# Mixer modulation per channel tile, and the first key projections tile by tile, in a hybrid DeltaNet block on eight cores

## The chip, the cores and the metric

The kernel is one decoder block on all 8 cores of one Trainium2 chip. Every core computes its own 128 of the 1024 tokens, and repeats for itself what all tokens before them need. The metric is the time in microseconds of the slowest core. Differences under about 2% are counted as no change.

## The reference, cut to what matters

```python
cond = silu(c)
mod = cond @ w_ada + b_ada                     # six vectors of D_MODEL = 1024
sh_m, sc_m, gt_m, sh_f, sc_f, gt_f = split(mod, 6)
hn = rms_norm(h, norm_mix_gain) * (1 + sc_m) + sh_m
proj = hn @ w_in                               # 1024 x 3340, all float32
u, qkv, z, b, a = split(proj)                  # b and a: 6 columns each, one per head
y_pool = pool_mixer(u)
y_gdn = gated_deltanet_mixer(qkv, z, b, a)     # causal conv of width 4, chunked delta rule
h = h + gt_m * (concat(y_pool, y_gdn) @ w_out)
hn = modulate(rms_norm(h, norm_ffn_gain), sh_f, sc_f)
h = h + gt_f * ffn(hn)
out = rms_norm(h, norm_final_gain)
```

## The kernel before, in words

Each engine has its own program, written out by hand in order; semaphores join them. The 1024 channels of x are KT = 8 tiles of 128 channels on the partitions, with 1024 tokens along the free axis, so one tile is 128x1024. Float32 products are made exact by splitting both factors in a rounded part (`hi`, ScalarE copy) and a rest (`lo`, a subtraction), with three matmuls for each product: lo by hi, hi by lo, hi by hi.

**Start.** SyncE's queue issues the small rows (c, gains, biases, conv weights, into `rows_t`), the eight tiles of x (into `hn_f`), then 16 pieces of `w_ada` for the mixer (`ada_mw`, four buffers), each 128 rows by 1024 columns. ScalarE squares every tile of x into eight buffers `xsq` (L745), VectorE adds them to one (L962), TensorE sums over partitions (L1458), VectorE scales (L985), GpSimd takes the root (L624), TensorE spreads it over the partitions (L1463) and ScalarE copies it to `rstd_row` (L748). GpSimd multiplies six tiles of x with it (L629) and VectorE two (L992).

**Modulation.** VectorE multiplies each piece of `w_ada` with its element of silu(c) and adds it up over the channels (`ada_mixer`, L974 and L978): eight pieces for the scale, eight for the shift, each 1024 columns wide. TensorE sums over partitions (L1473), and VectorE makes `gcol` and `mcol` of it (L997 to L1002). Then, for every tile, VectorE modulates (L1007), ScalarE makes `hn_hi` (L765), and `hn_lo` comes from VectorE for even tiles (L1011) and from GpSimd for odd ones (L672).

**Projection.** `STREAM` is the order of the weight blocks of 128 columns: kv 0, ba, q 0, q 1, kv 1, q 2, kv 2, u 0 and so on, 27 in all. Blocks kv (keys and values) and ba take all 1024 tokens, q, u and z only the last 128 and a few before them. ba is loaded as 128 columns of which 12 are wanted. A block goes through one of WS = 3 buffers: a DMA on SyncE (`w_load`, L495), which waits until the block three places before has been multiplied; ScalarE's `w_hi` (L752); GpSimd's `w_lo` (L634); then TensorE: `window_project` (L1486, 48 matmuls of 512 columns) or `small_project` (L1505, 24). Before kv 0 TensorE runs nine matmuls of `keep_clock` (L1447). Only kv 0 waits for `hn_lo` tile by tile. After every kv block VectorE does the conv (L1025 to L1037), ScalarE silu and square (L769, L772), TensorE the key norms (L1513). The remaining modulation vectors are summed by VectorE in between (`ada_piece`, L1099 and L1103, 32 pieces, with a buffer each from SyncE's queue), and their sums are made in `gate_half` (L1533) and `ffn_columns` (L1541) on TensorE.

**After it** come the chunked delta rule, the output projection and the feed-forward part, which the change leaves alone.

Of the kernel before, what the change touches and what calls it, by code (L numbers as in the profile page):

```python
# [21 lines left out]
P = 128  # L22
# [74 lines left out]
def build_program():  # L97
# [10 lines left out]
    w_ada = dram("w_ada", [D, 6 * D])  # L108
    b_ada = dram("b_ada", [1, 6 * D])
# [90 lines left out]
    ada_mw = [at(f"ada_mw{s}", ROWS + 4 * KB * s, [D]) for s in range(AM)]  # L200
    ada_macc = [at(f"ada_macc{i}", KV0 + 36 * KB + 4 * KB * i, [D]) for i in range(2)]
# [3 lines left out]
    rstd_row = at("rstd_row", KV0 + 32 * KB, [SEQ])  # L205
    xsq = [at(f"xsq{k}", KV0 + 4 * KB * k, [SEQ]) for k in range(KT)]
# [8 lines left out]
    ada_acc = at("ada_acc", ADA + 12 * KB, [D])  # L215
    hn_hi = at("hn_hi", H0, [KT, SEQ], F32R)
# [74 lines left out]
    with ctx:  # L291
# [1618 lines left out]
```

## Time and profile before

| what | value |
|---|---|
| median of 3 runs | 664.59 us (664.47 to 693.14) |
| profiled execution | span 663.7 us, core 4, the slowest |
| spans of the eight cores | 643.6 to 663.7 us |
| busy share PE / PEld / DVE / ACT / POOL | 82 / 65 / 61 / 31 / 38% |
| read from memory | 84.88 MB, 129 GB/s over the span |

The span runs from the first to the last instruction of the core. PE is TensorE's matmuls, PEld its weight loads, DVE VectorE, ACT ScalarE, POOL GpSimd, SP SyncE's queue. A lower case q behind an engine's name is its queue or sequencer. PEclk is the TensorE clock that was granted, as a part of full speed.

### The profile page before, as it was taken

To read this page: it belongs to the slowest core of one execution; us is meant where nothing else is said; L and a number is where in the kernel's file an instruction comes from. 1 tells how busy PE (TensorE), PEld (TensorE's weight loads), DVE (VectorE), ACT (ScalarE), POOL (GpSimd) and SP (SyncE) were. 2 spreads that over 40 slices of the span, in tenths; PEclk is the share of its full clock that TensorE was granted. 3 is DMA by queue.
4 is the path that set the end of the run, shared out by engine and by line. 5 is a ranking of instruction groups with operands and counts; after the bars stand their busy time and mean duration, and the time that the engine had idled before them with its cause. 6 is when DMAs were issued, how large, how long until landed. Compare 5 with 4: busy or idle time off the path is not lost.

```text
span 663.7 us, 15004 instructions; the slowest of 8 cores (643.6 to 663.7 us)
## 1 busy us (share of the span) xinstructions
PE 544.7 (82%) x6126; PEld 430.6 (65%) x6126; DVE 405.2 (61%) x585; ACT 205.4 (31%) x301; POOL 253.2 (38%) x138
## 2 busy tenths in 40 slices
PE   0412788998999999999789999989869588999983
PEld 0312467887888888878457666767657236877762
DVE  2787946756767687676444637637434526966742
ACT  4101313213322132125122123151024106657750
POOL 8583454212122454258063033040005500635482
PEclk9965999797989899889965989999879898999998
DMA  7976004433334355623000000000165166699920
GB/s 225 306 213 266 18 33 128 159 128 100 119 121 156 108 171 181 192 90 107 4 3 1 4 4 2 4 4 2 29 230 176 62 254 223 191 326 343 377 107 32
DMA packets 19383, 86.36 MB, mean 130 GB/s; under 512 B 2228, under 2 KB 2804, under 8 KB 15092
## 3 DMA queue, kind: packets, MB, share of 16 engines
q1 hardware_dynamic: 18660, 84.16, 37.6%
q8 instruction: 49, 0.80, 0.5%
q10 hardware_dynamic: 432, 1.18, 0.4%
q14 instruction: 18, 0.15, 0.1%
q0 software_dynamic: 224, 0.08, 0.1%
HBM read 84.88 MB, written 0.52 MB: 129 GB/s over the span
## 4 chain that ended last, share of the span: by engine, by line
PE 59%; DVE 11%; issue 10%; DMA 8%; ACT 5%; POOL 4%; SPq 1%; DVEq 0%; ACTq 0%; POOLq 0%
PE ps L1486 18%; PE ps L1660 9%; PE ps L1615 8%; PE ps L1447 6%; PE ps L1505 5%; PE ps L1822 4%; DMA w_raw<-w_in 3%; DVE ada_macc L978 3%; DMA g_raw<-w_gu 2%; POOL d_lo L711 2%; PE ps L1781 2%; PE ps L1621 2%; DMA hn_f<-x_t 2%; DMA ada_mw<-w_ada 2%; PE ps L1842 2%
## 5 line engine op out<-in xcount | busy, mean ns | idle before, releaser
L634 POOL TENSOR_TENSOR w_lo<-w_raw,w_hi 128x1024 fp32r<-128x1024 f32 x27 | 67.0, 2482 | 128.0 <-ACT w_hi L752 128.0
L711 POOL TENSOR_TENSOR d_lo<-d_raw,d_hi 128x2048 fp32r<-128x2048 f32 x11 | 56.6, 5156 | 113.9 <-ACT d_hi L843 113.9
L1486 PE MATMUL ps<-hn_hi,w_lo 128*128 128x512 f32 x208 | 71.4, 426 | 11.3 <-DVE hn_lo L1011 4.5
L752 ACT ACTIVATE w_hi<-w_raw 128x1024 fp32r<-128x1024 f32 x27 | 28.6, 1059 | 166.7 <-DMA w_raw<-w_in 166.7
L1397 DVE TENSOR_TENSOR g_lo<-g_raw,g_hi 128x2048 fp32r<-128x2048 f32 x20 | 58.4, 2938 | 19.7 <-ACT g_hi L838 19.7
L1486 PE MATMUL ps<-hn_lo,w_hi 128*128 128x512 f32 x208 | 68.4, 412 | 0.0
L1486 PE MATMUL ps<-hn_hi,w_hi 128*128 128x512 f32 x208 | 66.8, 403 | 0.0
L1103 DVE SCALAR_TENSOR_TENSOR ada_acc<-ada_w,cols,ada_acc 128x1024 f32<-128x1024 f32 x28 | 57.2, 2043 | 7.7 <-DMA ada_w<-w_ada 4.8
L1447 PE MATMUL ps<-ones,tri 128*128 128x512 bf16 x189 | 56.7, 418 | 4.5 <-ACT Um L874 4.0
L1486 PEld LDWEIGHTS ps<-hn_hi,w_lo 128*128 128x128 f32 x208 | 40.4, 202 | 24.8 <-issue 17.5
L1037 DVE SCALAR_TENSOR_TENSOR acc<-ps,cols,acc 128x1023 f32<-128x1023 f32 (+2 forms) x36 | 46.1, 1281 | 3.8
L1486 PEld LDWEIGHTS ps<-hn_lo,w_hi 128*128 128x128 f32 x208 | 41.8, 201 | 9.4
L1486 PEld LDWEIGHTS ps<-hn_hi,w_hi 128*128 128x128 f32 x208 | 41.3, 199 | 9.4
L862 ACT ACTIVATE Xq<-ps 128x192 f32<-128x192 f32 x40 | 13.2, 330 | 108.8 <-PE ps L1660 108.8
L838 ACT ACTIVATE g_hi<-g_raw 128x2048 fp32r<-128x2048 f32 x20 | 37.9, 1915 | 20.5 <-DMA g_raw<-w_gu 20.5
L649 POOL TENSOR_TENSOR slg_hi<-tri,gl_hi 128x768 fp32r<-128x768 f32 x8 | 11.7, 1468 | 75.3 <-PE ps L1557 69.0
L1822 PE MATMUL ps<-g_lo,h2n_hi 128*128 128x512 f32 x88 | 35.4, 402 | 3.8 <-DVE h2n_lo L1391 2.6
L1660 PE MATMUL ps<-Xq,Uq 32*32 32x32 f32 x1632 | 26.4, 200 | 13.5 <-issue 13.1
L1660 PEld LDWEIGHTS ps<-Tq,NA 32*32 32x32 f32 x1728 | 21.7, 110 | 24.1 <-issue 24.1
L1822 PE MATMUL ps<-g_hi,h2n_hi 128*128 128x512 f32 x88 | 34.8, 396 | 0.0
L1822 PE MATMUL ps<-g_hi,h2n_lo 128*128 128x512 f32 x88 | 34.8, 395 | 0.0
L1660 PEld LDWEIGHTS ps<-Xq,Uq 32*32 32x32 f32 x1632 | 22.2, 111 | 19.4 <-issue 18.5
(245 smaller groups left out, 1146.3 us busy)
## 6 DMA issues: line engine op xcount, KB each, us to landing
g_raw<-w_gu SPq DMA_DIRECT2D x22, 1024.0 KB, 10.4
ada_w<-w_ada SPq DMA_DIRECT2D x32, 512.0 KB, 5.3
w_raw<-w_in SPq DMA_DIRECT2D x27, 512.0 KB, 4.0
d_raw<-w_down SPq DMA_DIRECT2D x11, 1024.0 KB, 7.0
ada_mw<-w_ada SPq DMA_DIRECT2D x16, 512.0 KB, 5.4
hn_f<-x_t SPq DMA_DIRECT2D x8, 512.0 KB, 8.6
wo<-w_out SPq DMA_DIRECT2D x1, 4096.0 KB, 16.8
gate_m<-b_ada ACTq DMA_DIRECT2D x1, 512.0 KB, 4.9
```

What stands on the lines that cost most here:

```text
L634: g.tensor_tensor(w_lo[t % WS][:, :, :], w_raw[t % WS][:, :, :], w_hi[t % WS][:, :, :].bitcast(F32), ALU.subtract).then_inc(s_wlo, 1)
L711: g.tensor_tensor(d_lo[j % DS][:, :, :], d_raw[j % DS][:, :, :], d_hi[j % DS][:, :, :].bitcast(F32), ALU.subtract).then_inc(s_dlo, 1)
L838: a.activation(g_hi[h % GS][:, :, :], g_raw[h % GS][:, :, :], ACT.Copy).then_inc(s_ghi, 1)
L1037: last = v.scalar_tensor_tensor(out=dst[:, back:SEQ], in0=src[:, 0:SEQ - back], scalar=conv_col(j, HEADS + n), in1=dst[:, back:SEQ], op0=A ...
L1103: v.scalar_tensor_tensor(out=ada_acc[:, :], in0=ada_w[q % AW][:, :], scalar=ccol, in1=ada_acc[:, :], op0=ALU.mult, op1=ALU.add).then_inc(s ...
L1397: v.tensor_tensor(g_lo[h % GS][:, :, :], g_raw[h % GS][:, :, :], g_hi[h % GS][:, :, :].bitcast(F32), ALU.subtract).then_inc(s_glo, 1)
L1447: t_.matmul(ps[:, b, :], tri[:, :].bitcast(BF16)[:, 0:P], ones[:, :].bitcast(BF16).unsqueeze(1).to_broadcast([P, 2, 2 * P]), start=True, s ...
L1486: last = t_.matmul(ps[:, bank + b, :], w[t % WS][:, k, :], h[:, k, b * HALF:(b + 1) * HALF], start=(k == 0 and i == 0), stop=(k == KT - 1 ...
L1505: last = t_.matmul(ps[:, small_bank(item), 0:SEQ - lo], *ops, start=(k == 0 and j == 0), stop=(k == KT - 1 and j == 2))
L1615: last = t_.matmul(ps[:, b, n * P:(n + 1) * P], lhs(h), rhs(h), start=True, stop=True)
L1660: return t_.matmul(ps[row:row + size, b, col:col + size], lhs, rhs, start=True, stop=True)
L1822: last = t_.matmul(ps[:, 2 + j % 3, :], h[:, k, :], w[g % GS][:, n, :], start=(k == 0 and i == 0), stop=(k == KT - 1 and i == 2))
```

## The change

The mixer's part of `w_ada` is laid out anew on the host, outside of the timed kernel: `w_adam[j]` holds for output tile j the 128 scale columns and the 128 shift columns of all eight input tiles (1 MB in one DMA). The sum for tile j is then eight VectorE instructions on 256 columns, so that tile j's scale and shift are known while those of j + 1 are summed. x's squares are summed by TensorE straight into PSUM, tile by tile, from two buffers. VectorE normalises tiles 0 to 5 and GpSimd 6 and 7 (before: GpSimd 0 to 5, VectorE 6 and 7). ScalarE modulates and makes `hn_hi`. `hn_lo` of tile 0 comes from VectorE and of tiles 1 to 7 from GpSimd. TensorE multiplies each tile, as it appears, with kv 0, kv 1 and ba at once. ba is loaded as 32 columns (`w_ba`), and a stationary operand of 64 columns (lo and hi side by side, then hi and lo) gives both halves of the product, which the later transposition adds up. `STREAM` is kv 0, kv 1, q 0, q 1, q 2, kv 2 and so on, 26 blocks; the three weight buffers are turned by one place. The small rows are issued from ScalarE's queue, and `keep_clock(0, 9)` is gone. Core of the diff:

```diff
-for _n in range(NKV):
-    STREAM += [("kv", _n)] + ([("ba", 0)] if _n == 0 else []) + SMALL_AFTER[_n]
+STREAM = [("kv", 0), ("kv", 1)] + SMALL_AFTER[0] + SMALL_AFTER[1]
+for _n in range(2, NKV):
+    STREAM += [("kv", _n)] + SMALL_AFTER[_n]
...
 # SyncE (the small rows are now issued by ScalarE)
+            ada_mixer_load(0)          # each waits for s_macc, KT * (j - AM + 1), from j = 4
+            w_load(0)
+            sy.dma_start(wba_raw[...], w_ba).then_inc(s_bald, 16)
+            w_load(1)
+            for j in range(1, 5):
+                ada_mixer_load(j)
+            w_load(2)
+            for j in range(5, KT):
+                ada_mixer_load(j)
...
 # GpSimd, after the root
             w_lo_sub(0)
+            pool.wait_ge(s_bahi, 1)
+            for i in (0, 2):
+                g.tensor_tensor(wba[:, :, quarter(i)], wba_raw[:, :, :], ..., ALU.subtract)
+            w_lo_sub(1)
+            pool.wait_ge(s_rrc, 1)
+            for k in range(XN_POOL, KT):
+                g.tensor_tensor(hn_f[:, k, :], hn_f[:, k, :], rstd_row[:, :], ALU.mult)...
+            for k in range(1, KT):
+                hn_lo_sub(k)
...
 # ScalarE
+            for k in range(KT):
+                act.wait_ge(s_mod, k + 1)
+                ...
+                ch.link(a.activation(hn_f[:, k, :], hn_f[:, k, :], ACT.Identity,
+                                     scale=gcol[:, k:k + 1], bias=mcol[:, k:k + 1]))
+                a.activation(hn_hi[:, k, :], hn_f[:, k, :], ACT.Copy).then_inc(s_hhi, 1)
+                if k == 3:
+                    w_hi_copy(2)
...
 # VectorE
+            dve.wait_ge(s_xss, 1)
+            v.tensor_scalar(xms[:, :], ps[:, 0, 0:NCH], 1.0 / D, EPS, ALU.mult, ALU.add)...
+            for j in range(KT):
+                dve.wait_ge(s_adam[j % AM], 16 * (j // AM + 1))
+                for r in range(KT):
+                    ...   # r = 0: tensor_scalar; else wait for the one before, then
+                        last = v.scalar_tensor_tensor(out=macc[:, :], in0=ada_mw[j % AM][:, r, :],
+                                                      scalar=ccol, in1=macc[:, :], ...)
+                    if r == 2 and j:
+                        mixer_columns(j - 1)
+                if j < XN_POOL:
+                    x_normalise(j)
+                if j == 1:
+                    ...   # hn_lo of tile 0, after s_hhi
+            mixer_columns(KT - 1)
...
 # TensorE
+            for k in range(KT):
+                pe.wait_ge(s_xsq, k + 1)
+                for cc in range(NCH):
+                    last = t_.matmul(ps[:, 0, cc:cc + 1], xsq[k % 2][:, cc * P:(cc + 1) * P],
+                                     ones[:, 0:1], start=(k == 0 and cc == 0), ...)
...
+            mixer_sums(0)              # two matmuls over partitions, after s_macc
+            for k in range(KT):
+                if k + 1 < KT:
+                    mixer_sums(k + 1)
+                ...   # wait for hn_lo of tile k
+                ...   # ba: 4 matmuls of 64 stationary and 512 moving columns
+                for n in range(2):
+                    for i, (w, h) in enumerate(((w_lo, hn_hi), (w_hi, hn_lo), (w_hi, hn_hi))):
+                        for b in range(2):
+                            last = t_.matmul(ps[:, 2 * n + b, :], w[n][:, k, :], ...)
...
-            keep_clock(0, 9)
             for n in range(NKV):
                 if n >= 2:
                     pe.wait_ge(s_conv, n - 1)
-                window_project(("kv", n), 2 * (n % 2))
-                if n == 0:
-                    window_project(("ba", 0), 6)
+                    window_project(("kv", n), 2 * (n % 2))
```

## Rows read from the trace of the kernel before

**Rows 1.** The chain of waits, start to kv 2: start us, us, what.

```profile
6.46 11.88 DMA hn_f<-x_t
...
89.64 11.18 PE ps L1486 x48
...
107.99 11.14 PE ps L1486 x48
119.14 1.68 PE ps L1513 x16
120.81 2.89 PE ps L1505 x24
123.71 0.99 PE ps L1589 x8
124.70 13.66 PE ps L1486 x48
```

**Rows 2.** Busy time by stretch: length, PE, PEld, DVE, ACT, POOL, PEclk, DMA, GB/s.

```profile
5.00:22.00 17.00, 0.33 (x1) 0.04 (x1) 8.67 (x8) 9.95 (x10) 14.56 (x21) 1.00 1.00 307
...
38.00:61.00 23.00, 0.00 (x0) 0.00 (x0) 22.26 (x9) 3.17 (x3) 18.14 (x6) 0.50 0.70 243
...
125.00:300.00 175.00, 171.27 (x843) 145.74 (x842) 125.53 (x141) 45.65 (x55) 61.91 (x27) 0.89 0.43 138
```

**Rows 3.** Instructions in order of time, the first 40 us: start, us, [idle before].

```profile
5.44 0.29 DVE L957 COPY cols<-ps 128x128 f32<-128x128 f32 x1 [5.44 <-PE ps L1453]
5.82 1.28 ACT L741 ACT_TABLE_LOAD   x1 [5.82 <-DVE cols L957]
...
22.39 3.54 PE L1458 MATMUL ps<-ones,xsq 128*128 128x1 f32 x16 [17.06 <-DVE xsq L962]
30.08 3.76 PE L1463 MATMUL ps<-ident,rst 128*128 128x128 f32 x16 [4.15 <-POOL rst L624]
35.21 1.92 PE L1473 MATMUL ps<-ones,ada_macc 128*128 128x1 f32 x16 [1.38 <-DVE ada_macc L978]
```

**Rows 4.** VectorE by shape: count, busy us, mean ns, idle before.

```profile
L962 DVE TENSOR_TENSOR xsq<-xsq,xsq 128x1024 f32<-128x1024 f32 x7 | 8.6, 1231 | 7.9 <-ACT xsq L745 7.7 <-DVE xsq L962 0.2
...
L1271 DVE TENSOR_TENSOR NA<-ps,Em 128x384 f32<-128x384 f32 x16 | 8.6, 555 | 3.6 <-PE ps L1615 2.2 <-DVE Uq L1266 1.0 <-POOL Em L667 0.2
...
L1403 DVE TENSOR_TENSOR hid<-sg,ps 128x256 f32<-128x256 f32 x11 | 4.6, 414 | 6.9 <-ACT sg L848 6.9
...
L1220 DVE SCALAR_TENSOR_TENSOR y<-ps,pstat,psc_row 128x256 f32<-128x256 f32 x1 | 0.5, 484 | 0.2 <-DVE fcol L1123 0.2
```

**Rows 5.** VectorE in order of time, 20 to 90 us and 519 us: start, us.

```profile
23.96 4.06 DVE L978 SCALAR_TENSOR_TENSOR ada_macc<-ada_mw,cols,ada_macc 128x1024 f32<-128x1024 f32 x3 [1.05 <-DMA ada_mw<-w_ada]
...
38.22 12.88 DVE L978 SCALAR_TENSOR_TENSOR ada_macc<-ada_mw,cols,ada_macc 128x1024 f32<-128x1024 f32 x4 [0.23 <-DVE ada_macc L974]
...
519.53 1.76 DVE L1357 TENSOR_TENSOR oc<-oc,rnorm 128x6 f32<-128x6 f32 x1 [1.57 <-POOL oc L724]
```

**Rows 6.** GpSimd in order of time, the same stretches: start, us.

```profile
35.10 18.20 POOL L629 TENSOR_TENSOR hn_f<-hn_f,rstd_row 128x1024 f32<-128x1024 f32 x6 [5.16 <-ACT rstd_row L748]
...
84.67 2.49 POOL L672 TENSOR_TENSOR hn_lo<-hn_f,hn_hi 128x1024 fp32r<-128x1024 f32 x1 [2.79 <-ACT hn_hi L765]
...
519.38 1.89 POOL L719 CAST g_hi<-g_raw 128x2048 fp32r<-128x2048 f32 x1
```

**Rows 7.** SyncE's queue, ScalarE and GpSimd, 89 to 125 us: start, us, [idle before].

```profile
88.98 17.53 SPq L495 DMA_DIRECT2D w_raw<-w_in  x4
...
92.61 1.06 ACT L752 ACTIVATE w_hi<-w_raw 128x1024 fp32r<-128x1024 f32 x1 [8.08 <-DMA w_raw<-w_in]
...
93.81 2.40 POOL L634 TENSOR_TENSOR w_lo<-w_raw,w_hi 128x1024 fp32r<-128x1024 f32 x1 [1.96 <-ACT w_hi L752]
...
113.43 1.06 ACT L772 ACTIVATE acc<-kv 128x1024 f32<-128x1024 f32 x1
```

**Rows 8.** VectorE at the third conv, with its idle time before.

```profile
138.83 0.19 DVE L1025 TENSOR_TENSOR ps<-ps,mask 128x21 f32<-128x21 f32 x1 [4.75 <-PE ps L1486]
```

More of the change, by code:

```diff
@@ L624, in _, with hn_lo_sub @@
             g.tensor_tensor(rst[:, :], xms[:, :], mhalf[:, 0:NCH], ALU.pow).then_inc(s_rst, 1)
-            pool.wait_ge(s_rrc, 1)
-            for k in range(XN_POOL):
-                g.tensor_tensor(hn_f[:, k, :], hn_f[:, k, :], rstd_row[:, :],
-                                ALU.mult).then_inc(s_xn_p, 1)
+            def hn_lo_sub(k):
+                pool.wait_ge(s_hhi, k + 1)
+                g.tensor_tensor(hn_lo[:, k, :], hn_f[:, k, :], hn_hi[:, k, :].bitcast(F32),
+                                ALU.subtract).then_inc(s_hlo[1], 1)
             def w_lo_sub(t):
@@ L762, in _ @@
             act.dma_start(cnt[:, :, :], pool_cnt).then_inc(s_rowb, 16)
-            for k in range(KT):
-                act.wait_ge(s_hf, k + 1)
-                a.activation(hn_hi[:, k, :], hn_f[:, k, :], ACT.Copy).then_inc(s_hhi, 1)
             def kv_act(n):
@@ L1466, in _, with mixer_sums @@
             last.then_inc(s_rrow, 1)
[L1468 to L1473 removed]
+            def mixer_sums(j):
+                pe.wait_ge(s_macc, KT * (j + 1))
+                if j == 0:
+                    pe.wait_ge(s_rrc, 1)
+                else:
+                    pe.wait_ge(s_mod, j - 1)
+                for n in range(2):
+                    last = t_.matmul(ps[:, 6 + j % 2, n:n + 1], ada_macc[j % 2][:, n * P:(n + 1) * P],
                                      ones[:, 0:1], start=True, stop=True)
                 last.then_inc(s_mcols, 1)
+            mixer_sums(0)
+            for k in range(KT):
+                if k + 1 < KT:
+                    mixer_sums(k + 1)
+                if k == 0:
+                    pe.wait_ge(s_hlo[0], 1)
+                    pe.wait_ge(s_wlo, 2)
+                else:
+                    pe.wait_ge(s_hlo[1], k)
+                for b in range(2):
+                    r = slice(b * HALF, (b + 1) * HALF)
+                    for i, h in enumerate((hn_lo, hn_hi)):
+                        first = BA_ROWS * (1 - i)
+                        last = t_.matmul(ps[0:2 * BA_ROWS, 4 + b, :],
+                                         wba[:, k, first:first + 2 * BA_ROWS], h[:, k, r],
+                                         start=(k == 0 and i == 0), stop=(k == KT - 1 and i == 1))
+                if k == KT - 1:
+                    last.then_inc(s_bap, 1)
+                for n in range(2):
+                    for i, (w, h) in enumerate(((w_lo, hn_hi), (w_hi, hn_lo), (w_hi, hn_hi))):
+                        for b in range(2):
+                            last = t_.matmul(ps[:, 2 * n + b, :], w[n][:, k, :],
+                                             h[:, k, b * HALF:(b + 1) * HALF],
+                                             start=(k == 0 and i == 0),
+                                             stop=(k == KT - 1 and i == 2))
+                    if k == KT - 1:
+                        last.then_inc(s_proj, 1)
             def window_project(item, bank):
@@ L1875 @@
     w_in_t = np.stack([k_tiles(win[:, f:f + P]) for f in first])
+    wa = np.asarray(w_ada)[0].reshape(KT, P, 6 * D)
+    w_adam = np.stack([laid(np.concatenate(
+        [wa[:, :, D + j * P:D + (j + 1) * P], wa[:, :, j * P:(j + 1) * P]], axis=2)
+        .transpose(1, 0, 2).reshape(P, -1)) for j in range(KT)])
     wgu = np.asarray(w_gate_up)[0]
```

215 lines of the change are left out of this document (100 added, 115 removed).

## The prediction, as it was made before the result was known

> **What bounds the kernel now.** I read three views in this order. The chain of waits shows the order of limits: until 18.4 us the DMA of x, then VectorE, ScalarE and GpSimd in turn on `w_ada` and the tiles, and from 89.6 us on TensorE almost alone [rows 1]. The busy times by stretch say the same: from 38 to 61 us TensorE does nothing, its clock is at 0.50, and VectorE is busy 22.26 of 23 us; from 125 to 300 us TensorE is busy 171.27 of 175 us [rows 2]. So the change works on the part before 125 us, and whatever it moves the start of kv 2 by (124.70 us) is carried by a TensorE-bound stretch to the end. I therefore forecast that one moment. Third, VectorE against GpSimd: in that stretch four sums of VectorE took 12.88 us, 3.2 each, where three took 4.06 us before GpSimd began, 1.29 each with 0.1 between; GpSimd's six took 18.20 [rows 5, 6]. The two take turns.
>
> **What goes from TensorE.** ba (11.18 us) and kv 1 (11.14 us) leave the stretch after kv 0, and the wait for weights between them goes too [rows 1]. Before, kv 0 ended at 89.0 and kv 2 began 35.7 us later. This is the whole gain; the rest of the sum is what the new start costs.
>
> **When VectorE can begin.** It now waits for the sums of squares before its first sum; before, it had added four pieces by then. The small rows are issued from ScalarE's queue beside x and land under its load: I take the columns at 6.8 us, 1 us later than before. ScalarE then loads its table (1.28) and squares the first tile (1.06) by 9.6 us [rows 3, 7]. TensorE now runs a group of 16 for each of the eight tiles. Such a group took 3.54 us after long idleness and 1.92 us after two other groups had run [rows 3]. The slow figure is the clock's lower level of 1.2 GHz, the fast one 2.4. I take two cold and six warm ones, with 0.1 between: 2 x 3.64 + 6 x 2.02 = 19.4, so 29.0; ScalarE's 1.06 us squares and x's arrival (18.4, and some 2 us earlier now) hide behind it. With the tiny xms I let VectorE's sums begin at 28.5, as the second group may warm up inside. All warm would be 25.8, all cold 38.7. The loads are no limit: x and the first 1 MB block are there by 22 us at the 307 GB/s that the chip already moved then [rows 2], and each later block has over 6 us.
>
> **VectorE's own work.** A sum is now 256 wide. Nearest rows: 0.484 us for this operation at 256 from PSUM, 0.414 for a two-operand one; from 384 wide it is 0.555 and from 1024 it is 1.231 [rows 4]. I take 0.48, with 0.10 between as now [rows 5]. A block is one scalar multiplication (0.43 with its gap) and seven sums of 0.58: 4.49; eight blocks 35.9. Six normalisations of 1.23 + 0.1 make 8.0, `hn_lo` of tile 0 1.3, seven pairs of column instructions on one element each 3.5 (two of about 0.16 with gaps). Sum 48.7. Ends of the one unknown, 56 sums: at 0.414 it is 3.9 less, at 0.555 4.2 more.
>
> **What GpSimd takes from it.** A VectorE instruction of 6 elements, begun 0.15 us after a cast of GpSimd of 1.89, took 1.76, that is until that cast's end [rows 5, 6]. So what is lost is the length of GpSimd's instruction, not a share of VectorE's. Against wide instructions VectorE's price was 3.2 - 1.3 = 1.9. Shortening VectorE's instruction does not shorten this. The rule behind it is in the Trainium skill, "SBUF — State Buffer", Terms: the shared port pair is locked exclusively for a full instruction and the loser blocks. The trace agrees, with 1.76 of 1.89; if the two shared the port at half speed each, GpSimd's 24 us would cost 12 and not 20.9. Within VectorE's chain GpSimd issues `w_lo` 0 and 1, the normalisation of tiles 6 and 7, and `hn_lo` 1 to 6: ten instructions of 2.4 to 2.5 us [rows 6]. At 1.95 that is 19.5, at 1.6 (gaps used fully) 16, at 2.25 22.5. The two short subtractions for ba cost 0.7 each. Together 20.9.
>
> **The last tile.** VectorE ends at 28.5 + 48.7 + 20.9 = 98.1. Each tile period is about 8.3 us, against which the other engines' work is short: ScalarE 2.2, GpSimd 2.5, TensorE 16 matmuls at 11.18/48 = 0.233, 3.7 us. So two projections and ba are hidden, all but the last tile's. After VectorE's end: the partition sums 0.6, columns 0.5, modulate and `hn_hi` 2.3, `hn_lo` 2.5, then ba and kv 0 of tile 7 2.3, with waits 0.3: kv 0 is complete at 106.6, kv 1 at 108.0. Before, kv 0 was complete at 89.0, where the next weight load starts [rows 7]. The new start is 17.6 us longer.
>
> **From there to kv 2.** Three weight blocks are held until this moment, only the third (q 0) is ready. Before, the load of the next block was hidden under ba; that cover is gone. q 0 ends at +4.2 (1.4 for the end of kv 1, 2.8 of its own [rows 1]). q 1 needs a load that starts at +0: 3.6 to ScalarE's copy, 1.1 for it, 2.4 for GpSimd [rows 7], 2.8 of its own, so it ends by +10.2. The longer branch is ScalarE's order: the silu of kv 0 stands behind the copy of kv 2's weights, whose load waits for q 0. It is +4.2, load 3.6, copy 1.1, silu and square 2.2 [rows 7], key norms 1.7, q 2 2.9, transpositions 1.0 [rows 1]: kv 2 begins at +16.8 instead of +35.7. Then 106.6 + 16.8 = 123.4.
>
> **TensorE's clock.** With bursts of 4 us in 8.3 TensorE idles 4 us between tiles. An idle of 4.15 us stood between two groups that both ran at the slow rate [rows 3], and `keep_clock` is gone. If the last burst is partly at 1.2 GHz, kv 0's end comes 0 to 5 us later (twice 2.3, and tile 6's burst running into it). I take 1.5: 124.9 against 124.7.
>
> **Behind kv 2.** VectorE has then conv 1, q 2 and the ba scalars still to do, about 5.5 us more than before at the same point, but it idled 4.75 us before its third conv [rows 8]. I take 0.3, with 0 and 5 as ends. Sum: +0.5 us on the profiled execution of 663.7 us. The median of the runs is 0.9 above that span, and I add the same: 665.
>
> **Rivals.** *Cold start to end (slower).* The place is TensorE before and in the tile loop. If all eight groups of squares run at 3.54, VectorE's begin moves by 10.2; if the last bursts are wholly at 1.2 GHz, another 3.5 beyond what I took: 665 + 13.7 = 679. It decides when more than six of the eight groups take over 3 us. For it: both first groups were cold at 22 and 30 us. Against it: the third was warm after only 7.3 us of work. *Backlog (slower, but under 2%).* VectorE's extra work delays the first `gate_half`, where TensorE already waited for it: +5, 670. *No lock loss (faster).* If the short instructions slip between GpSimd's at small cost, 20.9 falls to about 5, and the time is 649. It decides below 0.7 us of loss for an instruction; the 6-element row speaks against it. With sums of 0.414 and a loss of 1.6 it would be 665 - 3.9 - 3.5 = 658, in the forecast's range. *The tiles do not appear one by one.* That the projection only starts after the last tile would need `hn_lo` to wait for all; each wait in the diff is for one tile, so this has no more than 2%, and gives 665 + 26.
>
> **How the numbers follow.** Forecast, 658 to 672, with 665 the likeliest: 0.76, including the backlog. Cold case and worse 0.12, the lock case 0.12. The range adds the bounds of the sums (-3.9 to +4.2), of the lock (-3.5 to +3), of the start (-2.7 to +10) and of the clock and backlog (-2 to +8). Not all at once: low 655, high 677. What 2% tells from no change is 13.3 us, 651.3 and 677.9: faster 0.12, same 0.76, slower 0.12.
>
> **What would show it.** Right: VectorE's sums begin near 28.5 us; a block takes 4.5 us free and 6.5 with one GpSimd instruction in it, and one sum in it takes over 2 us; kv 0 and kv 1 end within 2 us of each other near 107; kv 2 begins near 125; TensorE has a wait of some 3 us before q 1 and before the key norms. Wrong: a first sum after 35 us or before 25, tile periods under 7 us, waits of VectorE for blocks of `w_ada` (a load that I call hidden), or a kv 2 well off 125 us with the end not moved by the same amount.

## The result, and the profile after

The changed kernel takes **680.6 us** (median of 4 runs, 677.49 to 693.39) against 665.2 us for the kernel before in the same comparison (median of 4 runs, 664.47 to 693.14): ratio 1.0212, 95% interval 1.0167 to 1.0258. It is slower, and outside of the range of the prediction, 655 to 677; the interval leaves open whether by more than the 2% that count as a change. Some executions of every kernel are some per cent longer, with the cores of one die at a lower clock: the ratios leave them out, the median times do not. The profiled execution has a span of 678.1 us on core 5, the slowest (661.5 to 678.1 over the cores).

**The start.** TensorE of the changed kernel, core 5, in order of time: start, us, line, operands, count, [idle before]. These correspond to [rows 3].

```profile
13.52 0.45 PE L1473 MATMUL ps<-ident,rows_t 128*128 128x128 f32 x1 [13.52 <-DMA rows_t<-conv_w]
17.05 27.44 PE L1479 MATMUL ps<-ones,xsq 128*128 128x1 f32 x128 [3.08 <-ACT xsq L768]
46.82 3.75 PE L1485 MATMUL ps<-ident,rst 128*128 128x128 f32 x16 [2.33 <-POOL rst L626]
...
114.42 0.42 PE L1514 MATMUL ps<-hn_lo,wba 128*64 128x512 f32 x1 [0.28 <-POOL hn_lo L631]
...
117.64 0.61 PE L1522 MATMUL ps<-hn_hi,w_hi 128*128 128x512 f32 x2
...
124.81 0.45 PE L1557 MATMUL ps<-hn_hi,w_lo 128*128 128x132 f32 x1 [3.92 <-POOL w_lo L636]
...
129.96 3.51 PE L1565 MATMUL ps<-ones,acc 128*128 128x1 f32 x16
...
142.18 1.22 PE L1536 MATMUL ps<-hn_hi,w_lo 128*128 128x512 f32 x2
```

The first line waits for the small rows until 13.52 us; the columns, one instruction later, were at 5.44 us before. The second is the eight groups of squares as one unbroken piece: 128 matmuls in 27.44 us, 3.43 for each group of 16, with no gap between them. On all eight cores the piece lasts 27.43 or 27.44 us. The end of kv 0 and kv 1 is quick (0.61 for two matmuls). Then comes the wait of 3.92 us, and behind it everything is at half speed: the norms take 3.51 us (1.68 before, [rows 1]), and a pair of wide matmuls 1.22.

VectorE of the same core, the same columns:

```profile
44.60 0.17 DVE L992 TENSOR_SCALAR xms<-ps 128x8 f32<-128x8 f32 x1 [29.91 <-PE ps L1479]
...
45.23 8.36 DVE L1021 SCALAR_TENSOR_TENSOR ada_macc<-ada_mw,cols,ada_macc 128x256 f32<-128x256 f32 x7
53.51 3.36 DVE L1005 TENSOR_TENSOR hn_f<-hn_f,rstd_row 128x1024 f32<-128x1024 f32 x1
...
65.64 0.35 DVE L1017 TENSOR_SCALAR ada_macc<-ada_mw,cols 128x256 f32<-128x256 f32 x1
...
67.41 2.83 DVE L1021 SCALAR_TENSOR_TENSOR ada_macc<-ada_mw,cols,ada_macc 128x256 f32<-128x256 f32 x5
70.16 1.22 DVE L1005 TENSOR_TENSOR hn_f<-hn_f,rstd_row 128x1024 f32<-128x1024 f32 x1
71.29 2.46 DVE L1017 TENSOR_SCALAR ada_macc<-ada_mw,cols 128x256 f32<-128x256 f32 x1
...
79.04 2.43 DVE L1017 TENSOR_SCALAR ada_macc<-ada_mw,cols 128x256 f32<-128x256 f32 x1
...
105.02 2.83 DVE L1021 SCALAR_TENSOR_TENSOR ada_macc<-ada_mw,cols,ada_macc 128x256 f32<-128x256 f32 x5
...
117.01 0.19 DVE L1045 TENSOR_TENSOR ps<-ps,mask 128x21 f32<-128x21 f32 x1 [7.80 <-PE ps L1522]
...
155.63 0.19 DVE L1045 TENSOR_TENSOR ps<-ps,mask 128x21 f32<-128x21 f32 x1 [5.02 <-PE ps L1536]
```

It waits 29.91 us, until 44.60. The sum of one tile without GpSimd, from 65.64 to the next instruction at 70.16, is 4.52 us; a whole tile with a normalisation, 71.29 to 79.04, is 7.75. In each such tile the first multiplication takes 2.4 us instead of 0.35: it stands behind `hn_lo` on GpSimd, whose rows on the same core are these:

```profile
53.27 5.80 POOL L679 TENSOR_TENSOR hn_f<-hn_f,rstd_row 128x1024 f32<-128x1024 f32 x2
70.18 3.42 POOL L631 TENSOR_TENSOR hn_lo<-hn_f,hn_hi 128x1024 fp32r<-128x1024 f32 x1 [11.11 <-ACT hn_hi L789]
101.09 2.37 POOL L631 TENSOR_TENSOR hn_lo<-hn_f,hn_hi 128x1024 fp32r<-128x1024 f32 x1 [4.32 <-ACT hn_hi L789]
```

The last line of VectorE's rows, the third conv, was at 138.83 before [rows 8]: 16.8 us later on the slowest core.

SyncE's queue and ScalarE, from the end of kv 0:

```profile
116.97 4.32 SPq L490 DMA_DIRECT2D w_raw<-w_in  x3
...
121.12 1.06 ACT L772 ACTIVATE w_hi<-w_raw 128x1024 fp32r<-128x1024 f32 x1 [4.46 <-DMA w_raw<-w_in]
```

Busy time by stretch, columns as in [rows 2]:

```profile
22.00:30.00 8.00, 8.00 (x39) 8.00 (x39) 0.00 (x0) 2.11 (x2) 0.00 (x0) 1.00 1.00 330
...
118.00:121.00 3.00, 2.89 (x26) 2.71 (x24) 2.79 (x3) 0.00 (x0) 0.00 (x0) 1.00 0.80 240
121.00:125.00 4.00, 0.19 (x1) 0.22 (x2) 3.18 (x7) 2.11 (x2) 2.37 (x2) 0.74 0.72 217
125.00:142.00 17.00, 17.00 (x80) 16.88 (x80) 10.50 (x15) 4.63 (x6) 5.07 (x3) 0.50 0.41 134
...
150.00:300.00 150.00, 147.30 (x752) 126.36 (x751) 104.44 (x119) 41.35 (x50) 51.78 (x21) 0.92 0.46 151
```

From 125 to 142 us TensorE is busy throughout at a granted clock of 0.50; from 150 on it is the bound as before, so most of what is lost until the third conv stays lost.

**Where the time went**, as medians over the eight cores of the profiled execution (us): "begin" is `xms`, after which VectorE's sums may start (before: the scaling of the whole sum of squares, with four pieces of `w_ada` already added), "kv 0" the start of the first conv, "third" the start of the third conv, which is the end of kv 2. The ratio is to the kernel before, with its 95% interval. The rows below the second are the experiments, e0 to e7 run on one chip and e8 to e11 on another; the ratio is always to the kernel before as it ran beside them. The moments and the span are those of one execution each. The changed kernel stands in the table twice: its median times, 680.6 and 675.96, are of two comparisons.

| kernel | columns | begin | kv 0 | third | third - kv 0 | span | median time | ratio |
|---|---|---|---|---|---|---|---|---|
| before | 5.7 | 29.5 | 90.9 | 141.0 | 50.1 | 653.8 | 665.2 | 1 |
| changed | 13.9 | 44.4 | 117.4 | 155.9 | 38.5 | 667.5 | 680.6 | 1.0212 [1.0167, 1.0258] |
| e0_again | 13.6 | 44.1 | 117.5 | 156.0 | 38.5 | 667.4 | 675.96 | 1.0178 [1.0130, 1.0227] |
| e1_rows_sync | 6.1 | 37.5 | 110.9 | 150.1 | 39.2 | 663.1 | 670.6 | 1.0150 [1.0106, 1.0194] |
| e2_vector_squares | 13.3 | 31.4 | 105.0 | 144.5 | 39.5 | 654.1 | 665.13 | 1.0068 [1.0041, 1.0095] |
| e3_clock_q1 | 13.0 | 43.5 | 116.3 | 153.8 | 37.5 | 666.2 | 680.99 | 1.0296 [1.0239, 1.0354] |
| e4_clock_sums | 13.4 | 52.0 | 124.7 | 163.4 | 38.7 | 679.8 | 683.23 | 1.0322 [1.0281, 1.0362] |
| e5_ab | 5.7 | 27.9 | 101.5 | 140.2 | 38.7 | 653.2 | 660.49 | 0.9938 [0.9902, 0.9973] |
| e6_lo_vector | 13.6 | 44.1 | 111.2 | 151.1 | 39.9 | 663.5 | 670.63 | 1.0116 [1.0075, 1.0157] |
| e7_fourth_buffer | 14.0 | 44.5 | 117.2 | 149.8 | 32.6 | 661.4 | 674.08 | 1.0162 [1.0077, 1.0246] |
| e8_all | 5.8 | 27.6 | 98.0 | 130.1 | 32.1 | 638.8 | 651.77 | 0.9865 [0.9780, 0.9949] |
| e9_kv1_after | 5.8 | 27.6 | 100.1 | 145.5 | 45.4 | 657.3 | 666.14 | 1.0069 [1.0032, 1.0105] |
| e10_before_rows | 13.5 | 31.7 | 93.3 | 144.9 | 51.6 | 659.3 | 664.37 | 1.0031 [0.9997, 1.0065] |
| e11_all_kv1_after | 5.9 | 27.6 | 94.6 | 140.2 | 45.6 | 655.8 | 661.27 | 0.9979 [0.9940, 1.0019] |

So the change won 11.6 us between kv 0 and the third conv (50.1 to 38.5) and lost 26.5 before it (90.9 to 117.4). The third conv is 14.9 later, the span 13.7, the median time 15.4.

### The profile page after: what moved, and what is told of

Same layout as the page of the kernel before. It is cut to its first block, busy times and chain, and to the rows that moved or that the text cites. A ratio compares the mean times of both kernels' runs of the same rounds, so it can differ in the third digit from the quotient of the medians.

```text
span 678.1 us, 15306 instructions; the slowest of 8 cores (661.5 to 678.1 us)
## 1 busy us (share of the span) xinstructions
PE 575.6 (85%) x6221; PEld 462.8 (68%) x6221; DVE 392.8 (58%) x633; ACT 214.7 (32%) x309; POOL 246.0 (36%) x138
## 4 chain that ended last, share of the span: by engine, by line
PE 59%; DVE 15%; issue 9%; ACT 6%; DMA 5%; POOL 4%; ACTq 0%; DVEq 0%; SPq 0%; POOLq 0%
PE ps L1536 14%; PE ps L1707 8%; PE ps L1662 7%; PE ps L1557 6%; PE ps L1467 6%; PE ps L1869 4%; PE ps L1479 4%; DVE ada_macc L1021 3%; DVE ada_macc L1017 2%; POOL d_lo L720 2%; DMA g_raw<-w_gu 2%; PE ps L1668 2%; DMA w_raw<-w_in 2%; PE ps L1828 2%; PE ps L1889 2%
## 5 line engine op out<-in xcount | busy, mean ns | idle before, releaser
L1417 DVE TENSOR_TENSOR g_lo<-g_raw,g_hi 128x2048 fp32r<-128x2048 f32 x20 | 55.4, 2796 | 21.5 <-ACT g_hi L867 21.5
L1467 PE MATMUL ps<-ones,tri 128*128 128x512 bf16 x180 | 54.5, 419 | 6.2 <-ACT Um L903 4.3
L1536 PE MATMUL ps<-hn_hi,w_lo 128*128 128x512 f32 x160 | 54.3, 422 | 0.9 <-POOL w_lo L636 0.9
L1536 PE MATMUL ps<-hn_lo,w_hi 128*128 128x512 f32 x160 | 51.7, 406 | 0.0
L1123 DVE SCALAR_TENSOR_TENSOR ada_acc<-ada_w,cols,ada_acc 128x1024 f32<-128x1024 f32 x28 | 46.8, 1672 | 7.3 <-DMA ada_w<-w_ada 4.9
L1536 PE MATMUL ps<-hn_hi,w_hi 128*128 128x512 f32 x160 | 50.8, 400 | 0.0
L891 ACT ACTIVATE Xq<-ps 128x192 f32<-128x192 f32 x40 | 13.3, 331 | 103.9 <-PE ps L1707 103.9
L1536 PEld LDWEIGHTS ps<-hn_hi,w_lo 128*128 128x128 f32 x160 | 31.3, 200 | 8.5 <-issue 2.6
L1536 PEld LDWEIGHTS ps<-hn_lo,w_hi 128*128 128x128 f32 x160 | 31.9, 199 | 7.2
L1536 PEld LDWEIGHTS ps<-hn_hi,w_hi 128*128 128x128 f32 x160 | 31.4, 196 | 6.9
L1707 PE MATMUL ps<-Xq,Uq 32*32 32x32 f32 x1632 | 25.8, 198 | 11.7 <-issue 11.2
L1021 DVE SCALAR_TENSOR_TENSOR ada_macc<-ada_mw,cols,ada_macc 128x256 f32<-128x256 f32 x56 | 31.4, 561 | 5.1
## 6 DMA issues: line engine op xcount, KB each, us to landing
ada_mw<-w_adam SPq DMA_DIRECT2D x8, 1024.0 KB, 11.7
```

The lines of the kernel that those rows point to most:

```text
L1021: last = v.scalar_tensor_tensor(out=macc[:, :], in0=ada_mw[j % AM][:, r, :], scalar=ccol, in1=macc[:, :], op0=ALU.mult, op1=ALU.add)
L1123: v.scalar_tensor_tensor(out=ada_acc[:, :], in0=ada_w[q % AW][:, :], scalar=ccol, in1=ada_acc[:, :], op0=ALU.mult, op1=ALU.add).then_inc(s ...
L1417: v.tensor_tensor(g_lo[h % GS][:, :, :], g_raw[h % GS][:, :, :], g_hi[h % GS][:, :, :].bitcast(F32), ALU.subtract).then_inc(s_glo, 1)
L1467: t_.matmul(ps[:, b, :], tri[:, :].bitcast(BF16)[:, 0:P], ones[:, :].bitcast(BF16).unsqueeze(1).to_broadcast([P, 2, 2 * P]), start=True, s ...
L1536: last = t_.matmul(ps[:, bank + b, :], w[t % WS][:, k, :], h[:, k, b * HALF:(b + 1) * HALF], start=(k == 0 and i == 0), stop=(k == KT - 1 ...
L1707: return t_.matmul(ps[row:row + size, b, col:col + size], lhs, rhs, start=True, stop=True)
```

## The experiments

**e0_again: the changed kernel once more**, as the mark for the others on its chip.

> The changed kernel itself, beside the others of this call on the same chip, as the level that they are measured from. Every theory: the ratio to the kernel before of the first measurement, 1.021 (1.017 to 1.026).

It gave 1.0178, in agreement with the first comparison, and the same moments to 0.3 us. The experiments below are read against it. The experiments e1 to e4 ran in another comparison on that chip, so ratios are compared, not times.

**e1_rows_sync: the small rows back on SyncE's queue**, ahead of x.

```diff
+            sy.dma_start(rows_t[CT_C:CT_C + KT, :], ...).then_inc(s_rows, 16)   # and the five others
             ...                      # SyncE: the tiles of x
-            act.dma_start(rows_t[CT_C:CT_C + KT, :], ...).then_inc(s_rows, 16)  # and the five others
```

> The changed kernel with the small rows issued from SyncE's queue ahead of x again, as before the change. Theory S (the start is serial: small rows, silu, squares, eight sums on TensorE, and only then VectorE's chain): the columns are there near 5.8 us instead of 14.1, VectorE's first sum over the mixer weights begins near 37 instead of 44.8, and the time falls by the same 8 us, from 680.6 to about 672. Rival R1 (the arrival of x and of the first weight blocks sets the start, since x is issued 2.3 us later): 0 to 3 us. Rival R2 (VectorE's chain waits for blocks of weights once it starts earlier): the first sum moves by 8 us, but kv 0 ends only 4 us earlier.

The columns come at 6.1 instead of 13.6 us, the begin and kv 0 are 6.6 earlier, the span 4.3, where 8 was expected. In time it can't be told from e0_again (the intervals 1.0106 to 1.0194 and 1.0130 to 1.0227 overlap). The groups of squares are as slow as ever, in an unbroken piece again. Slowest core, TensorE in order of time:

```profile
10.46 27.44 PE L1479 MATMUL ps<-ones,xsq 128*128 128x1 f32 x128 [4.75 <-ACT xsq L768]
```

In the changed kernel the six rows had been issued from ScalarE's queue by 4.2 us and still landed after 13 us, beside the x and `w_ada` loads on the other queue. I had allowed them 1 us.

**e2_vector_squares: VectorE adds the squares**, as the kernel before did, but in order of arrival, and TensorE sums once.

```diff
+            for k in range(1, KT):
+                dve.wait_ge(s_xsq, k + 1)
+                ...
+                v.tensor_tensor(rstd_row[:, :], xsq[0][:, :] if k == 1 else rstd_row[:, :],
+                                xsq[k % 2][:, :], ALU.add).then_inc(s_xqu, 1)
 # TensorE
-            for k in range(KT):
-                pe.wait_ge(s_xsq, k + 1)
-                ...                  # 16 matmuls for every tile
+            pe.wait_ge(s_xqu, KT - 1)
+            ...                      # the same 16 matmuls once, from rstd_row
```

> The changed kernel, but VectorE adds the squared tiles to one tile (in the buffer that later holds the root) and TensorE sums over partitions once, in one group of 16 instead of eight. Theory S: small rows still come at 13.5 us, ScalarE squares eight tiles without waiting by about 26, one slow group of 3.5 us, VectorE's first weight sum near 30.5 instead of 44.8; time 680.6 - 14 = 666 to 667. Rival R1 (TensorE's long run of sums kept its clock up for what followed, so that without it the next groups are slower): less than 10 us are won. Rival R3 (what follows is limited by the weight blocks or by the split weights, not by VectorE's begin): kv 0 ends less than 8 us earlier.

Begin 12.7 earlier, kv 0 12.5, span 13.3, and the ratio falls by 0.011, close to what theory S gave (begin near 30.5, 14 us). This is the largest single cost of the change: seven extra groups of one-column matmuls, each longer than a whole addition on VectorE (1.23).

**e3_clock_q1: the clock kept up over the wait before q 1** by 16 filler matmuls.

```diff
+                    if item == ("q", 1):
+                        keep_clock(7, 16)
```

> The changed kernel with 16 wide matmuls whose product nobody reads (as the kernel before had nine ahead of kv 0) between q 0 and q 1, where TensorE idled 3.92 us. Theory K (that wait let the clock fall to 0.50, and q 1, the key norms, q 2, the transposition and the first sixth of kv 2 ran at half speed from 124.8 to 146.6 us): q 1 takes 2.8 instead of 5.1, key norms 1.7 instead of 3.5, q 2 2.8 instead of 5.1, the transposition 1.9 or less instead of 3.6, kv 2 begins 8 to 9 us earlier and the time is 680.6 - 9 = 671 or 672. Rival (q 1, q 2 and kv 2 wait for ScalarE's and VectorE's chains behind conv 0 anyway): each group is short, but waits appear between them, and less than 4 us are won.

TensorE of core 5, the slowest, in order of time:

```profile
120.40 3.63 PE L1467 MATMUL ps<-ones,tri 128*128 128x512 bf16 x16
126.34 0.45 PE L1557 MATMUL ps<-hn_hi,w_lo 128*128 128x132 f32 x1 [2.31 <-POOL w_lo L636]
...
140.15 3.62 PE L1638 MATMUL ps<-ident_q,ba_t 64*128 64x32 f32 x16
```

and of core 1:

```profile
119.37 3.63 PE L1467 MATMUL ps<-ones,tri 128*128 128x512 bf16 x16
122.98 0.30 PE L1557 MATMUL ps<-hn_hi,w_lo 128*128 128x132 f32 x1
...
127.51 3.54 PE L1565 MATMUL ps<-ones,acc 128*128 128x1 f32 x16 [1.66 <-ACT acc L802]
```

On core 5 the wait outlived the fillers by 2.31 us and q 1 was slow (0.45 for one). On core 1 it was covered and q 1 was fast, but then came 1.66 us of waiting for the square of kv 0, and the norms took 3.54. On cores 3 and 4, where this wait was 1.30 and 0.82 us, the norms took 2.04 and 1.92. The stretch became 1.0 us shorter and the profiled span 1.2, not the 9 us expected. The ratio, 1.0296 (1.0239 to 1.0354), lies above e0_again's (1.0130 to 1.0227) but overlaps the first comparison's (1.0167 to 1.0258), and the median time, 680.99, is that of the first comparison: so whether the fillers cost time is open. That they won none is shown.

**e4_clock_sums: fillers ahead of the groups of squares**, nine before the first, two before each other one.

```diff
             for k in range(KT):
                 pe.wait_ge(s_xsq, k + 1)
+                pe.wait_ge(s_const, 2)
+                keep_clock(1, 9 if k == 0 else 2)
```

> The changed kernel with wide matmuls whose product nobody reads ahead of the eight sums of squares: nine before the first, two before each other. Theory K2 (the sums on one column take 3.42 us for a tile because TensorE runs at its lower clock all through them, though it is busy without a gap): with the wide ones in between the 16 take 1.9, a tile 2.4 to 2.6 with its two fillers, the last sum ends near 38 instead of 44.5, and the time is about 675. Rival (the 3.42 us are what a weight load of 128 columns in float32 and one moving column cost at any clock at this place): the sums end later by the fillers, 4 to 7 us, and the time is 685 or more.

Core 2, the slowest, TensorE in order of time, and then its stretches; last the first two rows of core 4:

```profile
16.57 3.70 PE L1467 MATMUL ps<-ones,tri 128*128 128x512 bf16 x9 [3.19 <-ACT xsq L768]
20.11 1.84 PE L1481 MATMUL ps<-ones,xsq 128*128 128x1 f32 x16
21.81 0.59 PE L1467 MATMUL ps<-ones,tri 128*128 128x512 bf16 x2
22.24 2.48 PE L1481 MATMUL ps<-ones,xsq 128*128 128x1 f32 x16
24.58 1.01 PE L1467 MATMUL ps<-ones,tri 128*128 128x512 bf16 x2
25.39 3.41 PE L1481 MATMUL ps<-ones,xsq 128*128 128x1 f32 x16
```

```profile
20.00:30.00 10.00, 10.00 (x60) 9.10 (x58) 0.00 (x0) 3.17 (x3) 0.00 (x0) 0.66 1.02 333
30.00:40.00 10.00, 10.00 (x46) 9.27 (x47) 0.00 (x0) 2.11 (x2) 0.00 (x0) 0.50 0.39 130
```

```profile
16.22 4.00 PE L1467 MATMUL ps<-ones,tri 128*128 128x512 bf16 x9 [3.19 <-ACT xsq L768]
20.01 3.41 PE L1481 MATMUL ps<-ones,xsq 128*128 128x1 f32 x16
```

On core 2 the clock is up behind the nine wide fillers: the first group takes 1.84 us. It then falls while the engine is busy 10.00 of 10 us: 2.48 for the second group, 3.41 for those that follow, and even two fillers take 1.01 instead of 0.59. So it is the clock that makes a group take 3.4 us, and not a price of the instruction at this place, as the rival had it. This was seen on three of the eight cores (0, 2 and 6; 1.84, 1.84 and 2.15 for the first group). On the other five, core 4 among them, the fillers took 4.00 and all groups 3.41 from the first on: there the nine did not bring the clock up at all. Nor did two wide ones before each group, on any core. The begin moved by 7.9 the wrong way, and the time is that of neither theory (675 and 685). Why the clock stays down, or falls, while TensorE is busy with these groups, the runs do not show.

**e5_ab: e1 and e2 together.**

> The changed kernel with both cures of its start: small rows from SyncE's queue ahead of x, and VectorE adding the squares with one group of sums on TensorE. Theory S (the two are in series): columns near 5.8, last square near 21, one slow group, VectorE's first weight sum near 26 to 27 instead of 44.8 (18 us earlier), kv 0 ends near 99, and the time is 5 us under that of the vector squares alone: ratio to before about 1.00, some 14 us under the changed kernel. Rival R2 (started so early, VectorE waits for the 1 MB weight blocks behind x): idle time of VectorE before its weight sums of 2 us or more, and kv 0 no earlier than 102.

The begin is 16.2 earlier than in e0_again, kv 0 16.0, the span 14.2: the two share some 3 us (6.6 + 12.7 = 19.3), as with early rows the additions follow x's arrival, which I take to be the reason. With the start undone the changed kernel is as fast as the kernel before: 0.6% under it (0.9938, upper end 0.9973), which is clear of the noise but far below 2%. VectorE had no wait for a block of `w_ada`, so the rival is out.

**e6_lo_vector: every `hn_lo` on VectorE**, none on GpSimd while VectorE sums.

```diff
 # GpSimd
-            for k in range(1, KT):
-                hn_lo_sub(k)
+            pool.wait_ge(s_mod, KT)
 # VectorE, in the loop over tiles
-                if j == 1:
-                    ...              # hn_lo of tile 0
+                if j:
+                    dve_hn_lo(j - 1)
```

> The changed kernel with hn_lo of all eight tiles on VectorE instead of tiles 1 to 7 on GpSimd; GpSimd does its next weight subtractions only after VectorE's last column. Theory L (an instruction of GpSimd stops VectorE for its whole length): six stops of 2.05 us go and seven subtractions of 1.33 come, so VectorE's chain is 3 us shorter although it does more work, and the last tile's hn_lo takes 1.2 instead of 2.4: kv 0 ends 4 us earlier, time 676 to 677 beside 680.6. Rival (the two engines share the port, so VectorE lost only a part): the chain is 5 us or more longer, time 685.

VectorE of core 3, the slowest, start and us:

```profile
71.63 1.22 DVE L1009 TENSOR_TENSOR hn_lo<-hn_f,hn_hi 128x1024 fp32r<-128x1024 f32 x1
72.76 0.35 DVE L1021 TENSOR_SCALAR ada_macc<-ada_mw,cols 128x256 f32<-128x256 f32 x1
...
79.54 0.35 DVE L1021 TENSOR_SCALAR ada_macc<-ada_mw,cols 128x256 f32<-128x256 f32 x1
```

VectorE does one more instruction per tile and the tile period falls from 7.75 to 6.78 us, because the multiplication behind it takes 0.35 again and not 2.4. kv 0 comes 6.3 earlier, more than the 4 expected.

**e7_fourth_buffer: a fourth weight buffer**, so that q 1 is loaded and split before kv 0 ends, and ScalarE's silu of kv 0 ahead of the copy of kv 2's weights. The loads of the two gate rows, whose place the buffer takes, wait for q 1.

```diff
+            w_load(3)                # SyncE, ahead of the last pieces
...
-                if k == 3:
-                    w_hi_copy(2)
+                if k in (3, 5):
+                    w_hi_copy(2 if k == 3 else 3)
...
+                    if n == 0 and t == 5:
+                        kv_act(0)
```

> The changed kernel with a fourth weight buffer, used once: q 1's block is loaded and split before the last tile, q 2's and kv 2's loads start when kv 0 and kv 1 end, ScalarE does the silu and square of kv 0 before it copies kv 2's block, and the two gate rows are loaded after q 1. Theory W (what the changed kernel loses after kv 0 is the refilling of three buffers that all come free at once, and the half clock that follows the wait): q 1 follows q 0 without a wait, TensorE idles under 2 us in one piece, kv 2 begins 13 to 15 us after kv 0's end instead of 25.2, time 680.6 - 10 = 670 to 671. Rival V (VectorE's backlog of conv 0, conv 1 and weight pieces is the limit): kv 2 begins earlier but the gain is lost in waits before kv 3 or the first gate half; under 4 us are won.

Core 2, TensorE in order of time:

```profile
126.12 1.92 PE L1582 MATMUL ps<-ones,acc 128*128 128x1 f32 x16 [1.62 <-ACT acc L811]
...
132.71 3.62 PE L1653 MATMUL ps<-ident_q,ba_t 64*128 64x32 f32 x16
136.26 1.22 PE L1553 MATMUL ps<-hn_hi,w_lo 128*128 128x512 f32 x2
```

q 0 and q 1 run without a wait; kv 0 to the third conv is 5.9 shorter, the span 6.0. kv 2 begins 19.3 us after kv 0's end (median of the cores, 24.9 in the changed kernel) and not the 13 to 15 expected, and in time it can't be told from e0_again (the intervals overlap). On core 2 the norms were still fast behind a wait of 1.62 us, and the clock fell in q 2: from 128 to 136.3 us it was 0.53 though TensorE was busy throughout, and the transposition and the begin of kv 2 stayed slow. On the other cores, after a wait of 1.62 to 2.03 us, the norms took 2.13 to 3.33 us.

**e8_all: e1, e2, e6 and e7 together.**

> Both cures of the start, hn_lo on VectorE, and the fourth weight buffer together, on the changed kernel. If the four terms are separate stretches of one path (theories S, L and W), they add: from the ratio 0.994 of the first two, hn_lo takes 0.006 to 0.007 and the buffer 0.003 to 0.010 more, so a ratio of 0.980 to 0.985 to the kernel before, about 650 us. Rival V (VectorE's backlog after kv 0 is the real limit): it stays at 0.987 or above, with VectorE busy without a gap between kv 0's end and the first gate half.

**651.77 us, ratio 0.9865 (0.9780 to 0.9949)**: faster than the kernel before, by 1.35%, which may or may not reach the 2%. kv 0 is at 98.0, the third conv at 130.1, 10.9 earlier than in the kernel before, and the profiled span is 15.0 shorter. The four terms were expected to add to 0.980 to 0.985; the interval holds both that and the rival's 0.987 or above, so whether they add in full is open. It is the best of these kernels.

**e9_kv1_after: e5_ab with kv 1 whole after the tile loop.**

```diff
-                for n in range(2):
+                for n in range(1):
...
+            window_project(("kv", 1), 2)
```

> Both cures of the start, and kv 1 taken out of the tile loop: it is multiplied whole right after kv 0, as in the kernel before, so TensorE has 11.2 us more to do after the last tile. Theory W (hiding kv 1 under the tiles wins nothing, since the refilling of the weight buffers then lies bare and the clock falls): kv 2 begins 22 to 23 us after kv 0's end instead of about 25, q 1 and the key norms run at full clock, and the time equals that of both cures alone or is 2 us better, ratio 0.99. Rival H (kv 1 under the tiles is worth its 11 us or a good part): the time is 6 us or more longer, ratio 1.003 or above.

kv 0 is 1.4 earlier, but the third conv is 5.3 later, the span 4.1 longer and the ratio 0.013 higher, 8.7 us: so kv 1 under the tiles is worth 4 to 9 us, for a projection of 11 us, as the rival had it (kv 2 begins 32.5 us after kv 0's end, and not 22 to 23). Core 4, TensorE in order of time:

```profile
118.08 3.55 PE L1569 MATMUL ps<-ones,acc 128*128 128x1 f32 x16 [3.92 <-ACT acc L802]
```

The wait is not gone but has moved from q 1 to the norms, and the clock falls there: kv 1 covers the load of q 1, not that of q 2 and kv 2, whose copy stands ahead of the silu on ScalarE.

**e10_before_rows: the kernel before with nothing changed but the queue of the small rows**, ScalarE's as in the change.

```diff
-            sy.dma_start(rows_t[CT_C:CT_C + KT, :], ...).then_inc(s_rows, 16)   # and the five others
...
+            act.dma_start(rows_t[CT_C:CT_C + KT, :], ...).then_inc(s_rows, 16)  # and the five others
```

> The kernel before with one part of the change alone: the six small rows are issued from ScalarE's queue beside x. Theory S (a small row issued beside the loads of x lands 8 us later, and everything waits for it): columns near 14 instead of 6, VectorE's first weight piece near 30 instead of 22, time 6 to 8 us longer, ratio 1.009 to 1.013. Rival (the squares and the weight pieces catch up, since in this kernel they wait for x and for the pieces' loads until 36 us): 0 to 3 us, ratio under 1.005.

The columns are as late as in the change (13.5) but the begin moves by 2.2 only and kv 0 by 2.4, and the time by nothing that can be told (0.9997 to 1.0065), though its one profiled span is 5.5 longer: the rival was right, and theory S, with 6 to 8 us, was not. Core 1, ScalarE and VectorE:

```profile
15.62 7.66 ACT L745 ACTIVATE xsq<-hn_f 128x1024 f32<-128x1024 f32 x8
...
27.23 0.75 DVE L974 TENSOR_SCALAR ada_macc<-ada_mw,cols 128x1024 f32<-128x1024 f32 x1
```

With eight buffers ScalarE squares all tiles in 7.66 us and catches up. In the change it has two and waits 2.36 us before each tile for a slow group, so every microsecond of the rows' delay goes through. The same late transfer moves kv 0 by 2.4 us in one kernel and by 6.6 in the other.

**e11_all_kv1_after: e1, e2, e6 and kv 1 after the loop**, without the fourth buffer.

> Both cures of the start, hn_lo on VectorE, and kv 1 after the tiles instead of a fourth buffer. Theory W: within 2 us of the version with the fourth buffer if that one keeps TensorE fed, ratio 0.982 to 0.988; the tile loop holds only kv 0 and ba. Rival H: 6 us or more behind it.

kv 0 at 94.6 is 3.4 earlier than in e8_all, the third conv 10.1 later, the span 17.0 longer, and the ratio 0.9979 against 0.9865 (the intervals just touch): theory W, within 2 us, is wrong. With kv 1 left where it was, the three cures alone bring the kernel to where it had been before.

## Why the prediction was wrong, point by point

The prediction was wrong: 665 was forecast with 655 to 677, and it is 680.6. Two steps failed, the begin of VectorE's sums (16.1 us too early) and the prices behind kv 0 (8.4 us too low). By its own steps, on the profiled execution:

- **What bounds it, and that the start of kv 2 is carried to the end: right in kind.** The third conv is 16.8 us later on the slowest core and 14.9 in the median, the time 15.4.
- **What goes from TensorE: right.** kv 1 and ba run under the tiles. By e9_kv1_after, kv 1 there is worth 4 to 9 us.
- **When VectorE can begin: the step that failed.** 28.5 us was forecast, 44.6 measured, 16.1 later. Two terms make it. The columns were taken at 6.8 us from the words "land under its load"; the first group then began at 17.05 where 9.6 was meant, 7.4 later (e1_rows_sync: 6.6). The groups were taken as two cold and six warm, 19.4 us; all eight were cold, 27.44, 8.0 more. The last half microsecond is what had been taken off for the second group warming up inside. The third group of [rows 3], on which the warm ones rested, came after a transposition of 128 columns per matmul [rows 3], not after other one-column groups; the eight groups of the changed kernel stayed slow for 27.44 us on end, and in e4_clock_sums the clock fell during such groups. The end named for this, all cold by 38.7, was right about the groups but lacked the late rows.
- **VectorE's own work: a little less than forecast.** A free block took 4.52 us with its columns, against 4.49 + 0.5. From the begin to the last sum 63.3 us went by, of which 19.0 were stops, so 44.3 against 48.7.
- **What GpSimd takes: right.** Stops of 2.08 (2.43 - 0.35) were measured against the 1.95 taken, seven of them, and 4.4 in the first block (8.36 for seven sums of 0.56): 19.0 against 20.9. GpSimd is stopped too: its `hn_lo` took 3.42 us where it began beside a wide normalisation of VectorE and 2.37 where none ran. By the Trainium skill, "SBUF — State Buffer", Terms, the port pair that the two share is held for a full instruction and the loser blocks; the trace agrees in both directions, with these 2.08 and 1.05 us. So does e6_lo_vector, where moving work onto the bottleneck engine shortened its chain. I had found this loss and priced it, and did not ask what `hn_lo` would cost on VectorE: 1.13 instead of 2.08.
- **The last tile and the clock in it: right, the clock term too high.** From the last sum at 107.85 to kv 0's end 9.1 us, against 8.5 + 1.5; the last burst was fast. Up to here the sum had 108.1, and it was 117.0: +16.1 from the begin, -6.3 from VectorE's chain, -0.9 from here.
- **From there to kv 2: the second step that failed, by 8.4.** kv 2 began 25.2 us after kv 0 instead of 16.8. The load starts at +0; ScalarE's copy at +4.15 (3.6 taken); q 1 at +7.8 (+7.4); the square of kv 0 ends at +11.7 (+11.1). But q 1 took 5.15 us and not 2.8, the norms 3.5 (1.7), q 2 5.3 (2.9), the transposition 3.6 (1.0): I had forecast the wait before q 1 ("some 3 us"), had charged the clock for idle gaps between tiles, and left these four at full-speed prices from [rows 1]. The transposition also has 16 matmuls where [rows 1] has 8; no run shows it faster, so how much of its 3.6 is the clock's stays open. The branch that was named as the longer one, ScalarE's, did not bind: the square of kv 0 was ready at +11.7, q 1 at half speed ended at +12.95, and on no core did TensorE wait before the norms. The wait forecast there appears where q 1 runs fast: in e3_clock_q1 (0.82 to 2.14 us on six cores), e7_fourth_buffer (1.62 to 2.03) and e9_kv1_after (3.83 to 4.74). (The terms that the forecast names for the two branches add to 9.9 and 16.7, not 10.2 and 16.8.)
- **Backlog behind kv 2: right.** VectorE idled 5.02 us before the third conv (4.75 before, [rows 8]); TensorE is busy 147.30 of the 150 us from 150 on.
- **The rivals.** "Cold start to end", 679 with a chance of 0.12, gave nearly the measured number and its deciding point (more than six groups over 3 us) was met. Its place was only half right: 8.0 of its 10.2 came, the last bursts were not slow, and the rest is the late rows and the refilling, less the faster chain; that 679 came so near is in part luck. "No lock loss" is refuted by the stops of 2.08.

The sum with the measured terms: 16.1 - 6.3 - 0.9 + 8.4 = 17.3 later for kv 2 than the forecast 124.9, which is 142.2 as measured. The slowest core's span grew by 14.4 against 663.7, so about 3 us were made up later; where is not shown.

On the clock, the granted clock was 1.00 from 118 to 121 us, 0.74 over the stretch with q 1's wait of 3.92 us, and 0.50 behind it. The Trainium skill, "TensorE: Matmul & The Clock Gate", HAM oscillation, says the same of idle gaps between bursts: they bring the clock down. The same page of the Trainium skill, "What's actually happening", has activity release the throttle. By that alone the eight groups, which had no gap, would have risen to the upper level, an estimate of 8 x 1.92 = 15.4 us; the trace disagrees, with 27.44.

## What to carry to other kernels

When work is moved under another engine's chain, price the new start of that chain first: here it gave back more than the move had won. Sums over partitions with one moving column should be few: let VectorE add first, and sum once (12.7 us here, e2_vector_squares). And wherever a forecast contains a wait of TensorE, price what stands behind it at the lower clock, and ask of each transfer that leads a chain what is in flight beside it.

## What the runs showed of the hardware

- One-column float32 matmuls (128 x 128 stationary) took 0.214 us each for 27.4 us on end without a gap, on all cores. Where the clock had been raised before them (three of eight cores of e4_clock_sums), it fell while the engine was busy all the time: 1.84, 2.48, 3.41 us for three groups of 16, with two wide matmuls between them. In the stretch 22 to 30 us the granted clock is recorded as 1.00 though the groups take their slow 3.43 us; there the durations, not the record, tell the level (1.2 GHz).
- The transposition of 16 matmuls with 32 moving columns took 3.62 us on every core of the changed kernel and of all experiments built on it, whether the norms before it had taken 1.92 us or 3.55.
- Six small transfers, issued by 4.2 us on one queue, landed after 13 us while the large ones of x and `w_ada` were in flight from another, and at about 5 us when they stood ahead of these in the same queue (4.88 in the kernel before). Which of the two, the other queue or the load beside it, makes them late was not separated.
- A VectorE instruction of 0.35 us lost 2.08 us to a GpSimd subtraction of 2.4 us, and a normalisation of 1.22 us lost 2.14 us (3.36 at 53.51) to the normalisation that GpSimd had begun at 53.27: VectorE's own length made no difference.
